# A 16 KB bias round trip on the load queue, constants asked between weight units, x and unit 0 in column pieces, and slots that open stepwise, in an encoder layer on eight cores

### Which function is being tuned?

```python
proj = rmsnorm(h, attn_norm_g) @ w_in          # qa, ka, va, qb, kb, vb
bias = rel_bias_table[t5_bucket(rel)]          # rel = key - query; 8 heads
s = where(|rel| <= 128 and key in range, qb @ kb * scale + bias, -1e30)
ob = softmax(concat([s, sink]))[..., :-1] @ vb
h = h + concat([oa, ob]) @ w_out
h = h + square(relu(rmsnorm(h) @ w_up)) @ w_down
h = h + sigmoid(rmsnorm(h) @ w_gate) * rmsnorm(p @ w_ple)
out = rmsnorm(h)
```

### What does the change do?

The bias goes to DRAM once, as eight rows of 512 (16 KB). It is read back by a pattern that starts one element later for each partition, so partition r now holds the bias of query 63 - r: the queries of the band are in reversed order. To match, the queries are transposed by a matmul against `turn` (the identity for group A's half, a reversed one for group B's), and the band's probabilities are transposed against a reversed identity that puts them back in order. Both bias DMAs move from POOL to SP, the store behind unit 7 and the read behind unit 9, each with its wait on SP. The bias matmul moves behind step 1, DVE's addition behind the split of step 3. x block 0 and unit 0 come in four column pieces each, with semaphores of their own; x block 2 is asked behind unit 5, block 3 behind unit 10; the constants are asked between units 11 and 18. Slots 12 to 15 open after units 20, 21, 22 and 23, the other two `LATE` slots after 23; the `LAST` slots open after unit 32.

```diff
-ATTENTION_DONE = U_OUT + 12
+ATTENTION_DONE = U_OUT + 8
...
-    last = {n: -2 for n in NEAR} | {n: U_OUT - 1 for n in LATE} | {n: ATTENTION_DONE for n in LAST}
+    last = {n: -2 for n in NEAR} | {n: U_KVB + min(n - LATE[0], 3) for n in LATE} | {n: ATTENTION_DONE for n in LAST}
...
-        allowed = [n for n in last if n in NEAR or u >= U_OUT]
-        n = min(allowed, key=lambda n: (last[n], n))
+        n = min((n for n in last if last[n] < u), key=lambda n: (last[n], n))
...
-    bias_scratch = nc.dram_tensor("bias_scratch", (HEADS, (TOK + 1) * PITCH), f32, kind="Internal").ap()
+    bias_scratch = nc.dram_tensor("bias_scratch", (HEADS, PITCH), f32, kind="Internal").ap()
...
+            def store_bias():
+                sp.wait_ge(bias_sum, 1)
+                sp.dma_start(bias_scratch, bias_rows[:, :]).then_inc(bias_out, 16)
+
+            def load_bias():
+                sp.wait_ge(bias_out, 16)
+                for s in range(2):
+                    skewed = bass.AP(tensor=bias_scratch.tensor, offset=s * PITCH + REL0 - OWN0 - (TOK - 1),
+                                     ap=[[1, TOK], [2 * PITCH, HEADS // 2], [1, BAND]])
+                    sp.dma_start(bias[rows(s), :, :], skewed).then_inc(bias_in, 16)
...
-            load_x(0)
-            ...
-            load(0)
-            for b in range(1, XB):
-                load_x(b)
-            for u in range(1, 5):
-                load(u)
+            for k in range(CB):
+                part = slice(k * P, (k + 1) * P)
+                sp.dma_start(raw[:, 0, :].rearrange("p (t c) -> p t c", t=TT)[:, :, part], x_v[:, :, part]).then_inc(first_x_in[k], 16)
+                sp.dma_start(raw_of(0)[:, cols(k)], weights[0, :, cols(k)]).then_inc(first_w_in[k], 16)
+                if k == 1:
+                    load_bias_parts()
+            load_x(1)
...
+            for u in range(1, UNITS - 1):
                 load(u)
+                if u in (5, 10):
+                    load_x(u // 5 + 1)
+                if u == 7:
+                    store_bias()
+                if u == 9:
+                    load_bias()
+                if u == 11:
...
-            pool.wait_ge(slot_in[XB - 1], 16)
-            pool.wait_ge(bias_sum, 1)
-            pool.dma_start(bias_scratch.rearrange("h (r l) -> h r l", l=PITCH)[:, 0:TOK, :],
-                           bias_rows[:, :].unsqueeze(1).to_broadcast([HEADS, TOK, PITCH])).then_inc(bias_out, 16)
...
             for k in range(KT):
-                if k == 0:
+                keys_values(k)
+                if k == 1:
+                    pe.wait_ge(consts_in["bias_parts"], 48)
+                    pe.matmul(bank[0:HEADS, B_Q[0], :], table[:, :], onehot[:, :], start=True, stop=True).then_inc(bias_mm, 1)
+                if k == GROUPS - 1:
                     pe.wait_ge(bias_sum, 1)
-                keys_values(k)
...
+                pe.wait_ge(turn_ready, 4)
-                        last = pe.transpose(bank[:, B_Q[half], n * P:(n + 1) * P], q_tok[:, head * HD:(head + 1) * HD], ident[:, :])
+                        last = pe.matmul(bank[:, B_Q[half], n * P:(n + 1) * P], q_tok[:, head * HD:(head + 1) * HD], turn[:, 0:2, :],
+                                         start=True, stop=True)
...
+                    if i >= NA:
+                        last = pe.matmul(out_, in_, turn[:, 2:4, :], start=True, stop=True)
...
+            dve.tensor_copy(turn[:, 0, :], ident[:, 0:TOK]).then_inc(turn_ready, 1)
+            dve.tensor_copy(turn[:, 2, :], ident[:, TOK - 1::-1]).then_inc(turn_ready, 1)
+            for n in (1, 3):
+                dve.tensor_copy(turn[:, n, :], ident[:, P - 1:TOK - 1:-1]).then_inc(turn_ready, 1)
             for k in range(KT):
-                if k == 1:
+                halves_of(k)
+                if k == GROUPS - 1:
                     dve.wait_ge(bias_mm, 1)
                     ...
-                halves_of(k)
```

More of the change, by code:

```diff
@@ L191, in build @@
         fold_sum = sb("fold_sum", [P, P], f32)
+        turn = sb("turn", [P, 4, TOK], f32)
         norm_g = sb("norm_g", [P, 3, KT], f32)
@@ L224, in build @@
         slot_in = [sem(f"slot_in{s}") for s in range(SLOTS)]
+        first_x_in, first_w_in = ([sem(f"first_{a}_in{b}") for b in range(CB)] for a in "xw")
         last_in = [sem(f"last_in{b}") for b in range(CB)]
@@ L357, in _ @@
                                    ALU.mult).then_inc(tables_ready, 1)
-            pool.wait_ge(bias_out, 16)
-            for s in range(2):
-                first = REL0 - OWN0
-                skewed = bias_scratch.rearrange("(t s) n -> s t n", s=2)[s, :, first:first + TOK * (PITCH - 1)]
-                skewed = skewed.rearrange("t (r l) -> r t l", l=PITCH - 1)[:, :, 0:BAND]
-                pool.dma_start(bias[rows(s), :, :], skewed).then_inc(bias_in, 16)
             pool.wait_ge(consts_in["sinks"], 16)
@@ L407, in transpose_x @@
             def transpose_x(k):
-                if k % CB == 0:
+                if k < CB:
+                    pe.wait_ge(first_x_in[k], 16)
+                elif k % CB == 0:
                     pe.wait_ge(slot_in[k // CB], 16)
@@ L446, in _ @@
             transpose_x(1)
-            pe.wait_ge(consts_in["bias_parts"], 48)
-            pe.matmul(bank[0:HEADS, 7, :], table[:, :], onehot[:, :], start=True, stop=True).then_inc(bias_mm, 1)
             for k in range(KT):
-                if k == 0:
+                keys_values(k)
[3 more added lines that the diff above has]
+                if k == GROUPS - 1:
                     pe.wait_ge(bias_sum, 1)
-                keys_values(k)
                 if k + 2 < KT:
@@ L507, in transpose_probs @@
                 for m in range(BT if i >= NA else TT):
-                    last = pe.transpose(bank[:, S_BANK[i], m * P:(m + 1) * P], probs[:, i % NA, m * P:(m + 1) * P], ident[:, :])
+                    out_, in_ = bank[:, S_BANK[i], m * P:(m + 1) * P], probs[:, i % NA, m * P:(m + 1) * P]
+                    if i >= NA:
+                        last = pe.matmul(out_, in_, turn[:, 2:4, :], start=True, stop=True)
+                    else:
+                        last = pe.transpose(out_, in_, ident[:, :])
                 last.then_inc(prob_tr, 1)
```

46 lines of the change are left out of this document (26 added, 20 removed).

### What did one profiled run look like?

How to read it: one execution, slowest core, us unless ns; L and a number is a source line. 1 busy time by engine, 2 the same in 40 slices (tenths; PEclk the granted TensorE clock), 3 DMA queues, 4 the chain that set the end, 5 groups by cost and what they waited for, 6 DMA issues and landing times.

```text
span 664.2 us, 4858 instructions; the slowest of 8 cores (651.6 to 664.2 us)
## 1 busy us (share of the span) xinstructions
PE 477.6 (72%) x1998; PEld 192.2 (29%) x1998; DVE 97.4 (15%) x172; ACT 86.9 (13%) x208; POOL 19.2 (3%) x26
## 2 busy tenths in 40 slices
PE   5925899989999996566666666567666666666663
PEld 2604476558643322121111111111111112112111
DVE  2303542775330000000000000000000000001002
ACT  2301343556240001000001000001000001001002
POOL 0003200200000000000000000000000000000001
PEclk8976898889999987999999999999999999999997
DMA  8969999951499999999999999999999999999991
GB/s 243 337 137 299 354 345 346 314 175 64 151 315 344 346 351 320 331 350 348 346 335 337 343 345 343 345 334 342 347 343 337 335 343 343 346 336 337 338 324 48
DMA packets 33302, 204.58 MB, mean 308 GB/s; under 512 B 4312, under 2 KB 5944, under 8 KB 9600
## 3 DMA queue, kind: packets, MB, share of 16 engines
q1 hardware_dynamic: 32368, 202.17, 89.8%
q0 software_dynamic: 752, 1.84, 1.5%
q10 hardware_dynamic: 160, 0.26, 0.1%
HBM read 202.68 MB, written 1.57 MB: 308 GB/s over the span
## 4 chain that ended last, share of the span: by engine, by line
DMA 60%; PE 16%; DVE 1%; ACT 1%; issue 0%; POOL 0%; SPq 0%; POOLq 0%; DVEq 0%; ACTq 0%
DMA raw<-in_weights 41%; DMA raw_late<-in_weights 15%; PE bank L404 9%; DMA raw_last<-in_weights 5%; PE bank L424 1%; PE bank L427 1%; PE bank L430 1%; PE bank L517 1%; PE bank L502 1%; PE bank L508 1%; ACT junk L665 0%; POOL q_rstd L389 0%; DVE h L1006 0%; DVE gate L1004 0%; DVE kb_tok L954 0%
## 5 line engine op out<-in xcount | busy, mean ns | idle before, releaser
L404 PE MATMUL bank<-raw,act_b 128*64 128x512 f32 x416 | 100.3, 607 | 41.9 <-DMA raw<-in_weights 41.4
L404 PE MATMUL bank<-raw,act_a 128*64 128x512 f32 x376 | 91.6, 619 | 37.4 <-DMA raw<-in_weights 37.2
L404 PE MATMUL bank<-raw_late,act_a 128*64 128x512 f32 x200 | 48.5, 608 | 26.0 <-DMA raw_late<-in_weights 25.8
L404 PE MATMUL bank<-raw_late,act_b 128*64 128x512 f32 x176 | 44.6, 637 | 20.7 <-DMA raw_late<-in_weights 20.5
L404 PEld LDWEIGHTS bank<-raw,act_b 128*64 128x64 f32 x416 | 26.5, 137 | 109.3 <-DMA raw<-in_weights 56.5
L404 PEld LDWEIGHTS bank<-raw,act_a 128*64 128x64 f32 x376 | 24.4, 139 | 102.6 <-DMA raw<-in_weights 65.2
L424 PE MATMUL bank<-w_hi,x_hi 128*128 128x512 f32 x112 | 36.7, 448 | 19.1 <-ACT w_hi L631 15.5
L989 DVE TENSOR_SCALAR y<-bank,rstd 128x512 f32<-128x512 f32 x4 | 3.0, 751 | 287.6 <-PE bank L404 287.6
L765 ACT ACTIVATE y<-bank,rstd 128x512 f32<-128x512 f32 x4 | 2.8, 688 | 323.2 <-PE bank L404 323.2
L427 PE MATMUL bank<-w_lo,x_hi 128*128 128x512 f32 x112 | 34.6, 430 | 2.1 <-DVE w_lo L807 2.1
L404 PE MATMUL bank<-raw,xt 128*64 128x512 f32 x128 | 32.2, 656 | 4.2 <-DMA raw<-in_weights 4.2
(11 more groups left out here) (134 smaller groups left out, 246.4 us busy)
## 6 DMA issues: line engine op xcount, KB each, us to landing
raw<-in_weights SPq DMA_DIRECT2D x123, 1024.0 KB, 32.6
raw_late<-in_weights SPq DMA_DIRECT2D x48, 1024.0 KB, 33.4
raw_last<-in_weights SPq DMA_DIRECT2D x14, 1024.0 KB, 33.2
raw<-in_x SPq DMA_DIRECT2D x4, 1024.0 KB, 12.7
bias_scratch<-bias_rows POOLq DMA_DIRECT2D x1, 1024.0 KB, 25.5
raw<-in_weights SPq DMA_DIRECT2D x4, 256.0 KB, 26.9
bias<-bias_scratch POOLq DMA_DIRECT2D x2, 384.0 KB, 11.9
h<-in_x SPq DMA_DIRECT2D x2, 256.0 KB, 10.4
```

Of the source, the lines that this page charges most:

```text
L404: last = pe.matmul(bank[rows(b // 2), banks[b % 2], :], act, raw_of(u)[:, cols(b)], start=start, stop=stop)
```

### What were the times without the change?

| | |
|---|---|
| median of the runs | 670.01 us |
| profiled execution, its own time | 666.03 us |
| its span, on core 5, the slowest | 664.2 us |
| spans of the eight cores | 651.6 to 664.2 us |
| PE / DVE / ACT / POOL busy | 72% / 15% / 13% / 3% |
| moved by DMA | 204.58 MB, mean 308 GB/s |

### Did it help?

New time over old: 0.961, so faster.

Four runs each: 670.27 us before (669.90 to 670.64), 643.43 us after (642.12 to 646.47), a ratio of 0.961 with a 95% interval of 0.956 to 0.965. The profiled execution took 643.08 us; its slowest core, core 2, spans 641.3 us, the others 629.7 to 640.9. Forecast were 633.3 us, with 626 to 639 as the forecast's own range and 624 to 647 as the wide one, and a span of 627.5. The gain is there, a quarter smaller than forecast (26.8 us of medians for 37): the time lies outside the forecast's own range and inside the wide one. In the span the miss is larger, 22.9 us gained for 36.7. The forecast set the median 4 us above the profiled execution, as it was before; after the change the two lie 0.4 us apart, which by luck took 4 us off the miss.

The account below looks back on a forecast made before the run. Loads were taken as the limit from about 240 us, with two earlier holes to win. Savings 28.4 - 1.0 + 9.3 = 36.7 us gave span 627.5 and median 633.3 us; own range 626 to 639, wide range 624 to 647.

Parts of the forecast that it names:

- The start: Up to the first query units: step 0 near 8.3 us, four steps in 14.5 us, bias matmul 0.9 us.
- do the loads keep up?: Loads up to unit 19: 3.15 us each, 0.8 us for small packets, margins of a microsecond, losses past it paid in full.
- The group of 21.4 us: Up to unit 19: four steps and four query units take 21.4 us, counted three times in the sum.
- constants slow by themselves: Rival: constants carry the first hole with them to units 11 to 13; 10.3 us, 643 us, chance 0.08.
- less clock: Rival: PE gets less clock in the long unbroken start, 0.81 throughout; 15 us, 648 us, chance 0.10.
- The addition of `valid`: Before unit 19's end: POOL's addition holds DVE and so PE once, 2.13 us; it stays, later.
- SP's waits: Two new waits on SP, for `bias_sum` and the store's landing, cost nothing; rival: a gap of 6.6 us, 640 us, chance 0.13.
- The first hole: 28 to 56 us, 211 GB/s: the 1 MiB bias store clogs half the engines; the hole goes with the store.
- Units 20 to 23: The stage takes 49.4 us plus 1.0 us for query transposes as full matmuls, ending at 148.0 us.
- The slots: Slots opened after units 20, 21 and 22 let three more loads in during the stage: 9.3 us.
- the rival that SP comes too late for them: Rival: the early slots bring nothing because SP reaches them late; 9.3 us, 642 us, chance 0.05.
- stop and go: Rival: PE pauses with loads just keeping pace, clock drops to 1.2 GHz after gaps; 59 us, 692 us, chance 0.03.

Follow-up runs that it names:

- late2: Changed kernel with cos, sin, gains behind unit 17, bias read, sinks, valid behind unit 22, POOL's `x_rstd` ahead of the tables: 643.96 us, ratio 0.972.
- best: Changed kernel with x block 0 in two pieces, cos, sin, gains behind unit 16, bias read, sinks, valid behind unit 22: 644.39 us, ratio 0.959.
- x_whole: Changed kernel with x block 0 loaded in one DMA instead of four pieces: 653.07 us, ratio 0.972.
- old_store: Changed kernel with a 1 MiB store of the old store's shape added on POOL: 661.56 us, ratio 0.986.
- b_consts: Kernel before with only the constants moved between the unit loads, 1 MiB store kept: 656.24 us, ratio 0.990.
- plain_q: Changed kernel with the query transposes against the identity again, leaving out the reversal of the queries: 649.23 us, one execution.
- after_again: Changed kernel, unaltered, run again on the chip of b_consts and late2: 644.82 us, ratio 0.973.
- after_third: Changed kernel, unaltered, run on a third chip, that of best and plain_q: 650.47 us, ratio 0.968.
- no_step: Changed kernel with the old opening of slots, LATE only after unit 23, LAST after unit 36: 657.82 us, ratio 0.979.

### Why was the prediction right, and where it missed?

- **The start** came out by two misses that cancel: query units from 23.88 us on, 23.7 forecast, with the first key/value matmul at 9.78 for 8.3 and the four steps in 14.1 us for 15.4. The other cores have 23.2 to 26.5.
- **The term that was mis-sized: "do the loads keep up?"** with 0.8 us for small packets. The list had unit 5 split by 31.3; its split began at 35.17, and the fifth step is 4.6 us late. The ninth step is 6.7 late (59.39 for 52.7), unit 19 done 8.7. By the windows above, against the 339 GB/s of 15 to 45 us, the small transfers' stretches lack 5 x 89, 5 x 161, 15 x 57 and 22 x 50 KB: 3.2 MB, or 9.5 us at that rate. The sentence that a load past its margin "is paid in full" held about (9.5 us of loading, 8.7 us late), its price didn't: the pieces (5 to 15 us) lost 3.7 us where 0.8 was taken, inside their bound of 7.2, and `cos`, `sin`, gains, `h` and bias reads, put at their bytes alone and given no bound, lost the other 5.8. The two don't weigh alike: late2 and best win time at unit 19 by moving the later ones, x_whole none by leaving the pieces of x out, as PE then starts later.
- **The group of 21.4 us** hid two prices. A group takes 20.0 us at full clock (best, core 7: 33.9, 53.9 and 73.9 us) and 23.5 at 0.81 (late2, core 4: 34.4, 57.9 and 81.4). Cores at full clock with the small transfers out of the way are done with unit 19 at 94.7 to 97.7 us in five of six, near the 97.6 of the sum. That is partly luck: their fifth step comes at 33.9 to 36.6 us for 31.3, their groups take about 1 us less than 21.4, and the addition of `valid` (2.1 in the sum) lies behind unit 19 there. The rivals "constants slow by themselves" (643) and "less clock" (648), with 0.18 between them, describe what happened better than the forecast: each in part, and hiding one another, so that they don't add up. That the time equals the first one's 643 is luck too, as 4.0 us of the miss come from units 20 to 23.
- **The addition of `valid`**, priced at 2.1 us, held DVE and with it PE for 0.79 us (93.56 us).
- **SP's waits** cost nothing, as forecast, with the store landing at 44.5 us. old_store shows the rival from the other side: there the store's landing at 56.53 us left a gap.
- **The first hole** went, but the reading of the earlier trace rows laid it on the store, "and what SP has asked stands behind it". As much of it was what SP had not yet asked. The Trainium skill's rule (DMA: Bandwidth & Descriptors, Rules for kernel authors) on an outermost dimension under 16 agrees with the half-busy engines in the earlier trace rows, and b_consts shows its limit as an explanation here: 322 GB/s with the same store in flight.
- **Units 20 to 23**: 54.4 us for 50.4. The query transposes cost 2.0 us, not 1.0: sixteen instructions of the chain of waits after.
```profile
121.09 3.11 PE bank L500 x16
```
  That is 0.19 us for each of sixteen, and I had scaled the 0.26 of each of the twelve 256-column rows to 0.13 by width. The width gave less back; the upper bound of 3.0 us held. Some 2 us more go with the clock: 0.86 on this core, 0.95 before, and at full clock the stage took 52.2 (median). The last 1.0 us (plain_q's 50.4 for 49.4 before) has no cause that I can name; it lies within the spread of the kernel before over its eight cores, 47.7 to 51.0.
- **The slots** brought 8 to 11 us of span by five comparisons, 9.3 forecast, with 4.7 to 11.4 us in the times; the rival that SP comes too late for them fell.
- **The tail and the long stretch** stood (335 GB/s, 14.3 us), and "stop and go" fell: the longest wait on core 2 between 24 and 106 us is the 2.30 us shown.

### What carries over to other kernels?

Price a small transfer by the rate of a stretch in which such transfers run (178 to 289 GB/s here, at a DMA share of 0.93 to 0.99), not by its bytes, and where they must come early, put them where the matrix engine has work in hand. When a queue is slow, look both at what clogs it and at what its issuing engine has not asked for yet: here either cure alone brought unit 19 within 3 us of where both brought it. If two limits lie within a few us, test on cores that are free of one of them before you say which binds.

### What did the runs show of the hardware?

- **The clock of 0.81 came on whole dies in one execution, on pairs of cores in others, and in some not at all.** In the profiled execution of the kernel after cores 0 to 3 had it together, in pieces (0.81 to 0.82 on all four from 105 to 118 us), in all for 150 to 167 us, and cores 4 to 7 for 46 to 52. In after_again cores 0, 1, 4 and 5 had it from about 17 us to 177, and cores 2, 3, 6 and 7 from about 131 to 292. Two windows of its core 2:
```profile
15.00:130.00 115.00, 100.63 (x451) 64.91 (x449) 55.60 (x90) 44.08 (x122) 14.15 (x13) 0.96 1.00 321
165.00:290.00 125.00, 124.07 (x480) 42.95 (x476) 13.00 (x32) 12.21 (x29) 1.09 (x2) 0.81 1.00 340
```
  From 165 us on it cost nothing, as the loads kept their 340 GB/s. In after_third and no_step no core had it between 15 and 180 us. The Trainium skill (TensorE: Matmul & The Clock Gate, Part 1: The HAM clock gate) has this limit take a whole die for as long as the load lasts. The figure agrees, and in the kernel after's execution so does the die; in after_again it doesn't (cores 0 and 1 had a mean of 0.82 from 15 to 105 us, cores 2 and 3 of the same die 0.96). Nor did it last with the load: on core 2 of the kernel after it came and went while PE was busy for about nine tenths of the time.
- **A stretch with many packets of 512 B did not run at the rate of large ones.** DMA summary of core 2 after, 5 to 15 us:
```profile
DMA packets 2501, 2.14 MB, mean 214 GB/s; under 512 B 186, under 2 KB 1878, under 8 KB 2501
```
  Two thirds of the packets are of 512 B to 2 KB, and engines that are 0.93 to 0.98 busy move 214 GB/s, against 339 from 15 to 45 us. On core 1, with the pieces of x replaced by one load, the two halves of this stretch rose from 234 and 206 to 318 and 270 (x_whole). The Trainium skill (DMA: Bandwidth & Descriptors, Specifications) has 512 B as the least transfer for line rate; in this mix of 512 B and larger packets the trace doesn't agree.
- **An issue on SP can take long:** 15.32 us for one 64 KB constant before, where the issues of the kernel after at its start take 0.4 to 0.5 us. That SP waits in it for room in its queue is my reading; no row shows the queue's length.
